# Expert blocks of a mixture-of-experts decoder step: the last block's order, the PSUM clears and the row load moved

## The diff under test

For the experts of the loop, the order on TensorE at the end of an expert becomes: down product of block 5 (counted from 0), up product w1 of the next expert's first block, transpose of h of block 6, up product w3 of the next expert's first block, down product of block 6. Before it was: down product of block 5, transposes of h of block 6 and of the next rows, down product of block 6, both up products of the next expert. The next expert's rows are transposed before the down product of block 5. The ring's pieces are loaded in the new order, and the load of the rows is issued after the pieces of w2 of block 5, where it was issued ahead of the last pieces of w3. `clear_y` is dropped: the first down matmuls of an expert in each bank carry `start` instead, and the wait for the copy of the last y stands ahead of them. For this the first block of the loop over blocks and the last one are written out on TensorE. ScalarE copies y after the `silu` of the next expert and the last `turned`, and VectorE's `mul` waits for a piece count that fits the new order.

```diff
--- before.py
+++ after.py
@@ -508,15 +508,16 @@
                     pair(k, 8, tiles_of(moe_w2, e, i * 4, 4), i)
                     pair(k, 10, tiles_of(moe_w1, e, 0, DT)[:, :, bass.ds(i * FW + 2 * FW, FW)], i)
                 q = 6 * (FB - 1)
+                pair(k, q, tiles_of(moe_w3, e, 0, DT)[:, :, FW * (FB - 1):FW * FB])
+                pair(k, q + 2, tiles_of(moe_w2, e, 4 * (FB - 2), 4))
                 if ahead:
                     rows_in(k + 1, row + SLOTS)
-                pair(k, q, tiles_of(moe_w3, e, 0, DT)[:, :, FW * (FB - 1):FW * FB])
-                pair(k, q + 2, tiles_of(moe_w2, e, 4 * (FB - 2), 4))
-                pair(k, q + 4, tiles_of(moe_w2, e, 4 * (FB - 1), 4))
-                if ahead:
-                    pair(k, q + 6, tiles_of(moe_w1, e + 1, 0, DT)[:, :, 0:FW])
-                    pair(k, q + 8, tiles_of(moe_w3, e + 1, 0, DT)[:, :, 0:FW])
+                    pair(k, q + 4, tiles_of(moe_w1, e + 1, 0, DT)[:, :, 0:FW])
+                    pair(k, q + 6, tiles_of(moe_w3, e + 1, 0, DT)[:, :, 0:FW])
+                    pair(k, q + 8, tiles_of(moe_w2, e, 4 * (FB - 1), 4))
                     pair(k, q + 10, tiles_of(moe_w1, e + 1, 0, DT)[:, :, FW:2 * FW])
+                else:
+                    pair(k, q + 4, tiles_of(moe_w2, e, 4 * (FB - 1), 4))
                 if not isinstance(k, int):
                     return
                 sp.wait_ge(sem("flags"), 1)
@@ -1102,8 +1103,10 @@
                 silu(kb + (i + 1), pk + (i * 6 + 6))
                 turned(kb + i, pk + (i * 6 + 4))
                 if ahead:
+                    gathered(k + 1)
+                    silu(kb + FB, pk + (6 * FB))
                     turned(kb + (FB - 1), pk + (6 * FB - 2))
-                    gathered(k + 1)
+                    last = pk + (6 * FB + 4)
                 else:
                     if isinstance(k, int):
                         act.wait_ge(sem("rank_mm"), 2)
@@ -1112,6 +1115,7 @@
                         turned(kb + (FB - 1), pk + (6 * FB - 4), ht_last)
                     else:
                         turned(kb + (FB - 1), pk + (6 * FB - 2))
+                    last = pk + PIECES
                 if isinstance(k, int) and not ahead:
                     act.wait_ge(sem("y_mm"), 1)
                     a.activation(yh[0:SLOT, 0:2 * YW], Q[1][0:SLOT, 0, :], ACT.Copy).then_inc(sem("yh_ready"), 1)
@@ -1124,7 +1128,7 @@
                     act.sem_inc(sem("y_copied"), 1)
                     act.sem_inc(sem("y_stored"), 16)
                     return
-                act.wait_ge(used, pk + PIECES)
+                act.wait_ge(used, last)
                 act.wait_ge(sem("y_stored"), k * 16 + 16)
                 a.activation(ybuf[0:SLOT, 0:3 * YW], Q[1][0:SLOT, 0:2, :].rearrange("p j n -> p (j n)")[:, 0:3 * YW],
                              ACT.Copy)
@@ -1133,9 +1137,7 @@
                 ins.then_inc(sem("y_copied"), 1)
                 act.wait_ge(sem("y_copied"), k + 2)
                 act.dma_start(y_rows[bass.ds(row, SLOT), :], ybuf[0:SLOT, :]).then_inc(sem("y_stored"), 16)
-                if ahead:
-                    silu(kb + FB, pk + (6 * FB + 2))
-                else:
+                if not ahead:
                     act.wait_ge(sem("y_stored"), k * 16 + 32)
 
             def finish(again):
@@ -1856,7 +1858,7 @@
                     gates()
                 mul(kb + (i + 1), pk + (i * 6 + 8))
                 if ahead:
-                    mul(kb + FB, pk + (6 * FB + 4))
+                    mul(kb + FB, pk + (6 * FB + 2))
                 elif ends:
                     for t in range(TT):
                         add_back(t)
@@ -2452,13 +2454,6 @@
                                       xg[0:SLOT, P * d:P * (d + 1)], ident[0:SLOT, 0:SLOT])
                 mm.then_inc(sem("xg_turned"), 1)
 
-            def clear_y(k):
-
-                pe.wait_ge(sem("y_copied"), k + 1)
-                for bank in range(2):
-                    t_.matmul(Q[1][:, bank, 0:1], ident[0:GROUP, :], ident[0:GROUP, 2 * GROUP:2 * GROUP + 1],
-                              start=True, stop=False, skip_group_check=True)
-
             def head(k, e, row):
                 if not isinstance(k, int):
                     turn_rows(k)
@@ -2471,7 +2466,6 @@
                 up_m(1, k, 2, None)
                 if isinstance(k, int):
                     pe.wait_ge(sem("rows_copied"), 3 * TT)
-                clear_y(k)
 
             def body(k, e, row, ahead):
 
@@ -2487,7 +2481,7 @@
 
                     return ht[:, f, GROUP * n:GROUP * (n + 1)] if f < GROUPS else ht[:, n, SLOT:P]
 
-                def down_m(nth, q, reg, last, ends=False, between=None, ht=ht):
+                def down_m(nth, q, reg, begin, last, ends=False, between=None, ht=ht):
                     pe.wait_ge(sem("ht_ready"), nth + 1)
                     for half in range(2):
                         w = piece(k, q + half, reg)
@@ -2496,13 +2490,14 @@
                                       [(cb, c) for c in range(2) for cb in range(GROUPS)]):
                             f = 2 * half + c
                             bank, col = cb // 2, YW * (cb % 2)
+                            start = begin and f == 0 and col == 0
                             for n in range(GROUPS):
                                 mm = t_.matmul(Q[1][GROUP * n:GROUP * (n + 1), bank, col:col + YW],
                                                rows_of_h(ht, f, n), w[:, D * c + YW * cb:D * c + YW * (cb + 1)],
-                                               start=False, stop=(last and f == 3), skip_group_check=True)
+                                               start=start, stop=(last and f == 3), skip_group_check=True)
                             mm = t_.matmul(Q[1][SLOT:P, bank, col:col + YW], rows_of_h(ht, f, cb),
                                            w[:, D * c + 3 * YW:D * (c + 1)],
-                                           start=False, stop=(last and f == 3), skip_group_check=True)
+                                           start=start, stop=(last and f == 3), skip_group_check=True)
                             if by_bank and c == 1 and cb >= 1:
                                 mm.then_inc(sem("y_mm"), 1)
                         if by_bank:
@@ -2513,38 +2508,47 @@
                             between()
 
                 kb = k * FB
-                ends = isinstance(k, int) and not ahead
-
-                with pe.Fori(0, FB - 2 if ends else FB - 1) as i:
-                    pe.wait_ge(sem("hs_ready"), kb + i + 1)
-                    up_m(0, k, 4, i)
-                    turn(kb + i)
-                    up_m(1, k, 6, i)
-                    down_m(kb + i, 8, i, False)
+
+                pe.wait_ge(sem("hs_ready"), kb + 1)
+                up_m(0, k, 4, None)
+                turn(kb)
+                up_m(1, k, 6, None)
+                pe.wait_ge(sem("y_copied"), k + 1)
+                down_m(kb, 8, None, True, False)
+                with pe.Fori(0, FB - 3) as i:
+                    pe.wait_ge(sem("hs_ready"), kb + i + 2)
+                    up_m(0, k, 10, i)
+                    turn(kb + i + 1)
+                    up_m(1, k, 12, i)
+                    down_m(kb + i + 1, 14, i, False, False)
                 q = 6 * FB - 8
-                if ends:
-                    pe.wait_ge(sem("hs_ready"), kb + (FB - 1))
-                    up_m(0, k, q, None)
-                    turn(kb + (FB - 2))
-                    up_m(1, k, q + 2, None)
+                pe.wait_ge(sem("hs_ready"), kb + (FB - 1))
+                up_m(0, k, q, None)
+                turn(kb + (FB - 2))
+                up_m(1, k, q + 2, None)
+                if ahead:
+                    turn_rows(k + 1)
+                elif isinstance(k, int):
                     pe.wait_ge(sem("pm_ready"), 2 * TT)
                     for t in range(TT):
                         r = rows[t]
                         mm = t_.transpose(Q[0][:, 3, P * t:P * t + r], pm[0:r, t, :], ident[0:r, 0:r])
                     mm.then_inc(sem("rank_mm"), 1)
-                    down_m(kb + (FB - 2), q + 4, None, False, between=lambda: turn(kb + (FB - 1)))
-                    down_m(kb + (FB - 1), q + 6, None, True, True, None, ht_last)
-                    return
-                turn(kb + (FB - 1))
-                if ahead:
-                    turn_rows(k + 1)
-                down_m(kb + (FB - 1), q + 6, None, True)
+                ends = isinstance(k, int) and not ahead
+                down_m(kb + (FB - 2), q + 4, None, False, False,
+                       between=(lambda: turn(kb + (FB - 1))) if ends else None)
                 if ahead:
                     pe.wait_ge(sem("hs_ready"), kb + FB)
                     pe.wait_ge(sem("xgt_ready"), k + 3)
-                    up_m(0, k, q + 8, None)
-                    up_m(1, k, q + 10, None)
-                    clear_y(k + 1)
+                    up_m(0, k, q + 6, None)
+                    turn(kb + (FB - 1))
```

(7 more changed lines are left out.)

## The program it belongs to

```python
def swiglu(x, w1, w3, w2):
    return (jax.nn.silu(x @ w1) * (x @ w3)) @ w2

def moe_swiglu(x, router, w1, w3, w2):
    bs, t, d = x.shape
    xt = x.reshape(-1, d)
    logits = (xt @ router).astype(F32)
    top_v, top_i = lax.top_k(logits, TOP_K)
    gates = jax.nn.softmax(top_v, axis=-1)
    combine = jnp.sum(jax.nn.one_hot(top_i, N_EXPERTS, dtype=F32) * gates[..., None], axis=1)
    out = jnp.zeros(xt.shape, F32)
    for e in range(N_EXPERTS):
        out = out + combine[:, e:e + 1] * swiglu(xt, w1[e], w3[e], w2[e]).astype(F32)
    return out.astype(x.dtype).reshape(bs, t, d)
```

## The kernel as it stood

| | |
|---|---|
| median of 3 runs | 1488.8 us (1485.0 to 1488.93) |
| profiled execution, its own time | 1485.0 us |
| its span in the profile | 1483.2 us |
| TensorE matmul (PE) busy | 1453.7 us, 98% |
| TensorE weight load (PEld) busy | 1384.1 us, 93% |
| VectorE busy | 432.6 us, 29% |
| ScalarE busy | 325.1 us, 22% |
| mean HBM traffic over the span | 320 GB/s |
| granted TensorE clock, mean | 0.996 |

### Its profile

One profiled execution on the slowest core, in us unless ns is written; L12 is line 12 of the kernel. 1 busy time (PEld: TensorE's weight loads), 2 busy tenths in 40 slices (PEclk: granted clock), 3 DMA queues, 4 the chain that ended last, 5 costly groups with the idle time before them and its releaser, 6 DMA issues.

```text
span 1483.2 us, 45976 instructions
## 1 busy us (share of the span) xinstructions
PE 1453.7 (98%) x20875; PEld 1384.1 (93%) x20876; DVE 432.6 (29%) x508; ACT 325.1 (22%) x381; POOL 69.5 (5%) x65
## 2 busy tenths in 40 slices
PE   9998999999999999999999999999999999999996
PEld 8988899999999989999999999999999999999894
DVE  6898866565677620000000000000000000000004
ACT  5644353433353320010010010001001001001012
POOL 1035200000000020000000000000000000001000
PEclk9999999999999999999999999999999999999998
DMA  8645686777648149999999999999999999999994
GB/s 310 220 130 177 221 310 245 268 269 270 232 152 316 40 164 396 392 376 394 396 374 395 394 376 395 393 378 394 394 378 392 396 378 393 394 377 397 388 393 184
DMA packets 214033, 475.95 MB, mean 321 GB/s; under 512 B 8811, under 2 KB 26315, under 8 KB 213981
## 3 DMA queue, kind: packets, MB, share of 16 engines
q1 hardware_dynamic: 210536, 466.47, 86.1%
q10 hardware_dynamic: 2164, 4.40, 0.8%
q0 software_dynamic: 1280, 4.33, 0.8%
HBM read 445.53 MB, written 29.66 MB: 320 GB/s over the span
## 4 chain that ended last, share of the span: by engine, by line
PE 86%; DMA 1%; DVE 1%; ACT 0%; issue 0%; DVEq 0%; SPq 0%
PE Q L2442 25%; PE Q L2438 15%; PE Q L2500 13%; PE Q L1981 8%; PE Q L1982 8%; PE Q L1983 8%; PE Q L2503 7%; PE Q L2482 2%; DMA ring<-in_moe_w 1%; PE Q L2415 0%; PE Q L2451 0%; PE Q L2341 0%; PE Q L2459 0%; PE Q L2369 0%; ACT yrows L1149 0%
## 5 line engine op out<-in xcount | busy, mean ns | idle before, releaser
L2442 PE MATMUL Q<-ring,xgt 128*32 128x128 f32 x5376 | 605.3, 273 | 0.0
L2438 PE MATMUL Q<-ring,xgt 128*32 128x384 f32 x5376 | 597.9, 487 | 0.0
L2442 PEld LDWEIGHTS Q<-ring,xgt 128*32 128x32 f32 x5376 | 582.2, 110 | 0.0
L1981 PE MATMUL Q<-xh,whi 128*128 128x264 f32 x1024 | 294.3, 287 | 5.5 <-DVEq L1285 1.8
L2500 PE MATMUL Q<-ring,ht 128*32 128x256 f32 x3960 | 295.2, 379 | 2.7 <-DMA ring<-in_moe_w 2.2
L2503 PE MATMUL Q<-ring,ht 128*32 128x256 f32 x1320 | 294.5, 379 | 0.0
L1982 PE MATMUL Q<-xl,whi 128*128 128x264 f32 x1024 | 291.7, 285 | 0.0
L1983 PE MATMUL Q<-xh,wlo 128*128 128x264 f32 x1024 | 290.3, 284 | 0.0
L1840 DVE TENSOR_TENSOR hx<-hs,Q 128x384 f32<-128x384 f32 x56 | 31.1, 554 | 883.0 <-PE Q L2442 883.0
L2438 PEld LDWEIGHTS Q<-ring,xgt 128*32 128x32 f32 x5376 | 215.1, 109 | 10.4 <-issue 8.1
L1981 PEld LDWEIGHTS Q<-xh,whi 128*128 128x128 f32 x1024 | 193.3, 189 | 8.2 <-issue 4.2
(11 more groups left out here) (282 smaller groups left out, 837.3 us busy)
## 6 DMA issues: line engine op xcount, KB each, us to landing
ring<-in_moe_w SPq DMA_DIRECT2D x336, 1024.0 KB, 9.4
raw<-in_ffn_w SPq DMA_DIRECT2D x42, 1024.0 KB, 6.3
raw<-in_hgrn_w_in SPq DMA_DIRECT2D x16, 1024.0 KB, 6.1
raw<-in_conv_w_in SPq DMA_DIRECT2D x12, 1024.0 KB, 5.8
xg_rows<-zeros SPq DMA_DIRECT2D x6, 1536.0 KB, 9.5
y_rows<-zeros SPq DMA_DIRECT2D x6, 1536.0 KB, 9.6
raw<-in_hgrn_w_out SPq DMA_DIRECT2D x4, 1024.0 KB, 5.1
raw<-in_conv_w_out SPq DMA_DIRECT2D x4, 1024.0 KB, 5.5
```

Of the source, the lines that this page charges most:

```text
L1981: t_.matmul(out, w[wslice], xhi, start=start, stop=False, **kw)
L2438: t_.matmul(out[g_, 0:MAIN], xgt[:, kt, g_], w[:, FW * c:FW * c + MAIN], start=(kt == 0), stop=(kt == DT - 1), skip_group_check=True)
L2442: mm = t_.matmul(out[SLOT:P, TAIL * n:TAIL * (n + 1)], xgt[:, kt, g_], w[:, FW * c + MAIN:FW * (c + 1)], start=(kt == 0 and n == 0), stop= ...
```

## Forecast, written ahead of the run

TensorE was taken to bound the expert stage. Clears -5.0, split transposes +1.4 and the later row load +4.2 summed to +0.6 us, no change that matters: 1488.5 us, 8 times in 10 between 1482 and 1497.

## Timing with the edit

The edit cost 3.0% of the run time.

The changed kernel takes 1531.06 us (1530.3 to 1533.8, 4 runs) against 1488.87 us: a ratio of 1.0295, 95% interval 1.0272 to 1.0319. It is 42 us slower. The profiled execution took 1530.12 us with a span of 1528.4 us, 45.2 us over the span before. Between the traces the difference is 3 us larger than between the medians, because the profiled execution of the kernel before, 1485.0 us, was its fastest, 3.9 us under its median; that of the changed kernel was 0.9 us under.

What follows compares the result with a forecast made beforehand.

Steps and rivals of the forecast that it cites:

- the longer straight code of TensorE: TensorE's written-out code: could add issue gaps, but the rows showed no sign of that; no size in the sum.
- The row load: Load of xg, issued four pieces later relative to the ring: wait of some 0.6 us in seven experts, +4.2 us.
- a late landing: Load of xg queues behind more ring, lands 2 us late: adds 10 us, about 1498 us; chance of slower overall 0.22.
- The gain from the clears: Clearing matmuls removed from TensorE's sequence: about 0.65 us each, times eight experts, 5 us less.
- the transposes are split: Transposes of xg and hx on TensorE drain twice: estimated 0.2 us more in seven experts, +1.4 us.
- TensorE bounds the stage: Expert stage: TensorE waited only 2.2 us for a piece, so only changes to its own sequence count.

## Looking back

### Why the prediction was wrong

It forecast 1488.5 us, no change, with a range up to 1497 us; the kernel took 1531 us.

**The step that failed.** The prediction set aside the longer straight code of TensorE in one sentence: it might add issue gaps, but the rows showed no sign of that. So it stood at nothing in the sum. The rows were those of the kernel before, whose code was still held, and could not show it. This term is nearly the whole of the slowdown. The change writes out two of the six looped blocks on TensorE, so a pass of the loop over experts holds 596 matmuls with their weight loads instead of 304. In the changed kernel's trace TensorE stands still for 4.9 to 5.1 us at each of the six jumps from the end of that loop to its start, 30.2 us in all, waiting for nothing that the profile shows. With nothing changed but the same two blocks written out in the kernel before (same matmuls, same order, same waits), the kernel took 1527.6 us against 1490.0: 37.6 us, beside the 42 us of the change. With one of the two blocks written out, 451 matmuls in a pass, it took 1531.2 us. With the changed kernel's loop over experts written out on TensorE, so that it has no such jump (the unrolled changed kernel), the pauses were gone and it took 1497.9 us, 33 us less than the changed kernel and 7.8 us more than the kernel before.

**What the jump waits for.** Instruction transfers, as far as the traces can tell. The kernel before makes 40 of them, of 16 KB, and none from 700 to 1340 us; the changed kernel makes 113, of which 56 are in that stretch, and the kernel before with the two blocks written out also 113. At each of the changed kernel's six pauses one transfer starts 0.4 to 0.7 us ahead of the pause and another 2.1 to 2.4 us into it (the first two at 670.0 and 672.6 us, the pause at 670.4). The Trainium skill, "Runtime: NRT & Kernel Launch", section "Instruction fetch mechanics", says that an engine's sequencer fetches its code in 16 KiB blocks on a DMA queue of its own, ahead and in order, and that a taken branch whose target isn't in the current window of two pages has to fetch it first. The blocks of 16 KB and the pause at the jump agree; the two pages don't, as the next lines show. The same section gives TensorE an instruction memory of 128 KiB, which is 8 such blocks. In the unrolled changed kernel 47 transfers brought about 5.5 passes of 596 matmuls, some 70 matmuls each. By this estimate 304 matmuls are about 4.4 blocks, or 71 KB, 451 are 6.5 blocks, or 106 KB, and 596 are 8.5 blocks, or 140 KB. The measurement decides: 4.4 blocks, more than two pages, were held, and 6.5 blocks, less than 128 KiB, no longer. So a loop has to stay clearly below that figure. That blocks fetched ahead push out the start of the loop would explain it, but no run here separates it.

**What the pause costs besides itself.** In the changed kernel the granted clock was full before the pause and half, 1.2 GHz, when TensorE came back. The steps of an up product, groups of six matmuls, then took 0.64 us instead of 0.32 for four to eight steps, about 14 us over the six pauses. With the 30.2 us of the pauses themselves that is 44 us, where the two traces are 45.2 us apart. The medians are 42 us apart, as the trace of the kernel before is that of its fastest execution, 3.9 us under its median. In the kernel before with the two blocks written out the same sum is 28.8 us and about 14 us, against 41.7 us between the traces.

**The row load.** The prediction gave the later load of the next expert's rows a wait of 0.6 us in seven experts, 4.2 us. That step was right in kind and too large for the changed kernel: the matmuls of the transposes waited 2.6 us there, in two experts, where they had not waited before, and the rows landed after 10.0 us (median) instead of the 10.7 us assumed. The size depends on how full the transfer queue is. The pauses let the ring fill up. In the unrolled changed kernel, which has no pauses, the rows took 11.9 us to land and the matmuls waited 11.9 us for them, in six experts, near the 10 us that the prediction had named for a late landing.

**The gain from the clears.** The prediction took 0.65 us off each expert for the clearing matmuls, and put back 0.2 us because the transposes are split. In the traces that holds for TensorE by itself: with the shortest time of each product and each set of transposes added up, an expert takes 115.4 us in the kernel before and 114.9 us in the unrolled changed kernel, 0.5 us less. It didn't come out as time.

**What bounds the stage.** With the load of the rows also moved back to its old place, the unrolled changed kernel took 1498.6 us, where 1485 had been expected; TensorE then waited 14.0 us for pieces of the ring. The prediction said that TensorE bounds the stage, from 2.2 us of waits for pieces. That was too simple: from 700 to 1340 us the transfers ran at 388 GB/s in the kernel before, where TensorE set the pace, and at 385 in the unrolled kernels, where TensorE waited for the ring or the rows. Even the kernel before, with only its loop unrolled, took 1494.9 against 1490.6 us, with 8.3 us of such waits in its trace. That the supply is at a ceiling is a reading of these traces, argued and not shown by a run. In the unrolled changed kernel with the early rows, pieces land after 12.8 instead of 9.3 us at 385 instead of 388 GB/s. By the profile's count the packets of the weights' queue took 102.9% of the 16 DMA engines' time there, and already 103.6% in the kernel before. Why the supply is a little lower in the unrolled kernels was not separated. Their instruction transfers took 0.5% of the engines' time in the unrolled changed kernel and 0.2% in the unrolled kernel before, where the kernel before had none. And no run has the new order in a pass as short as 304 matmuls, so what the order gives or costs there by itself stays open.

### What to carry to other kernels

Before you write out part of a loop, count the instructions of the whole loop that surrounds it, outer loops included, and look at whether the profile before shows instruction transfers in that loop: none means that it is held and can be lost. Here the pass was held at 304 matmuls and lost at 451, and each jump back then cost 5 us of standstill and about 2 us of low clock. And where an engine hardly waits for transfers, compare the rates as well: if the need is already within a per cent of what the transfers deliver, as 388 and 385 GB/s here, time taken off the engine can turn into waits for data.

### What was not expected of the hardware

A jump back to code that is no longer held costs 4.7 to 5.7 us of pause here, in the four kernels that had it, with two instruction blocks of 16 KB fetched around it, under 390 GB/s of weight traffic. Far longer code without the jump has no such pauses at all. And a jump back to code that is held cost nothing that shows: in the kernel before it stands between the clearing matmuls and the next product, and that step took 0.53 us there (667.73 to 668.26) and 0.53 us in the same kernel unrolled (667.08 to 667.61). After a pause of 5 us the granted clock had gone from full to half: in the changed kernel it was 1.00 ahead of the second pause, 0.50 from 797.0 to 800.4 us, behind it, and 0.88 from 800.4 to 803.8 us.
